# Mixer and MoE layer: pooled rows evicted ahead of two ada_w sums and a weight part, b_gu loaded and rounded later

**Profile.** One profiled execution on the slowest core, in us unless ns is written; L12 is line 12 of the kernel. 1 busy time (PEld: TensorE's weight loads), 2 busy tenths in 40 slices (PEclk: granted clock), 3 DMA queues, 4 the chain that ended last, 5 costly groups with the idle time before them and its releaser, 6 DMA issues.

```text
span 1193.0 us, 14717 instructions
## 1 busy us (share of the span) xinstructions
PE 1091.7 (92%) x5125; PEld 443.7 (37%) x5126; DVE 403.8 (34%) x664; ACT 195.7 (16%) x311; POOL 10.1 (1%) x13
## 2 busy tenths in 40 slices
PE   4999969799999999999999999999999999999996
PEld 1777557333333333333333333333333333333332
DVE  1665585522223233322222222222222222222225
ACT  4574233400000011000000000000000000100002
POOL 0010000000000000000000000000000000000000
PEclk9999989799999999999999999999999999999999
DMA  9997493879999999999999999999999997999993
GB/s 349 385 336 275 151 345 122 345 294 424 422 423 422 424 422 424 422 424 422 423 422 425 422 424 422 425 422 423 422 424 422 424 384 315 422 425 420 424 422 138
DMA packets 66857, 455.84 MB, mean 382 GB/s; under 512 B 7638, under 2 KB 8634, under 8 KB 18682
## 3 DMA queue, kind: packets, MB, share of 16 engines
q1 hardware_dynamic: 64416, 453.14, 92.6%
q10 hardware_dynamic: 2426, 2.49, 0.7%
HBM read 454.56 MB, written 1.05 MB: 382 GB/s over the span
## 4 chain that ended last, share of the span: by engine, by line
PE 50%; DMA 29%; DVE 9%; SPq 5%; ACT 4%; issue 2%; ACTq 0%; DVEq 0%
DMA ring<-in_w_gu 27%; PE ps L738 24%; PE ps L764 11%; PE ps L724 3%; SPq L331 3%; SPq L337 2%; DVE area L1412 2%; PE ps L511 1%; PE ps L513 1%; PE ps L512 1%; DVE area L1409 1%; DVE area L1406 1%; PE ps L749 1%; ACT area L1042 1%; DVE w_lo L1145 1%
## 5 line engine op out<-in xcount | busy, mean ns | idle before, releaser
L738 PE MATMUL ps<-ring,area 128*64 128x512 f32 x1848 | 422.3, 599 | 23.0 <-DMA ring<-in_w_gu 20.6
L1432 DVE TENSOR_TENSOR merged<-merged,ps 128x2048 f32<-128x2048 f32 x33 | 75.5, 2287 | 564.9 <-PE ps L724 564.9
L738 PEld LDWEIGHTS ps<-ring,area 128*64 128x64 f32 x1848 | 129.6, 137 | 305.6 <-issue 257.1
L764 PE MATMUL ps<-late,area 128*64 128x512 f32 x512 | 113.4, 595 | 5.2 <-ACT area L1046 5.2
L1042 ACT ACTIVATE area<-area 128x512 f32<-128x512 f32 x33 | 20.8, 630 | 564.3 <-DVE area L1406 564.3
L724 PE MATMUL ps<-ye,area 64*128 64x512 f32 x272 | 67.6, 615 | 0.7 <-ACT ye L1048 0.7
L1145 DVE TENSOR_TENSOR w_lo<-ring,w_hi 128x1024 fp32r<-128x1024 f32 x42 | 52.3, 1252 | 45.7 <-ACT w_hi L906 45.7
L764 PE MATMUL ps<-area 128*64 128x512 f32 x272 | 62.1, 598 | 5.6 <-ACT area L1046 5.6
L691 PE MATMUL ps<-x_sb,area 128*64 128x512 f32 x272 | 65.9, 606 | 0.8 <-DVE area L1386 0.8
L764 PEld LDWEIGHTS ps<-late,area 128*64 128x64 f32 x512 | 36.5, 137 | 71.8 <-issue 68.6
L738 PE MATMUL ps<-late,area 128*64 128x512 f32 x264 | 63.1, 598 | 0.0
(11 more groups left out here) (218 smaller groups left out, 884.8 us busy)
## 6 DMA issues: line engine op xcount, KB each, us to landing
ring<-in_w_gu SPq DMA_DIRECT2D x224, 1024.0 KB, 24.2
late<-in_w_dn SPq DMA_DIRECT2D x32, 2048.0 KB, 27.6
late<-in_w_gu SPq DMA_DIRECT2D x32, 1024.0 KB, 25.5
area<-in_w_dn SPq DMA_DIRECT2D x32, 1024.0 KB, 25.8
ring<-in_ada_w SPq DMA_DIRECT2D x24, 1024.0 KB, 8.3
const<-in_w_dn SPq DMA_DIRECT2D x16, 1024.0 KB, 25.8
vu<-in_w_dn SPq DMA_DIRECT2D x16, 1024.0 KB, 26.7
ring<-in_w_in SPq DMA_DIRECT2D x14, 1024.0 KB, 9.3
```

Of the source, the lines that this page charges most:

```text
L738: last = mm(o, xg[:, kk % 4, (kk // 4) * CAP:(kk // 4 + 1) * CAP], slot_at(at)[:, c0:c0 + BANK], start=False, stop=(kk == GU_UNITS - 1))
L764: last = mm(ps[CAP * h:CAP * h + CAP, DOWN, :], lhs, slot_at(at)[:, r * D + h * BANK:r * D + (h + 1) * BANK], start=(u == 0 and r == 0), s ...
L1432: V.tensor_tensor(yacc[:, :, :], yacc[:, :, :], ps[:, TURN:8, :].rearrange("p (t h) n -> p t (h n)", t=TT), ALU.add)\
```

**Starting point.**

| | before |
|---|---|
| median of 3 runs (lowest, highest) | 1196.63 us (1195.27, 1198.63) |
| profiled execution: time, span | 1194.74 us, 1193.0 us |
| PE busy | 1091.7 us, 92% |
| DVE busy | 403.8 us, 34% |
| ACT busy | 195.7 us, 16% |
| DMA | 455.84 MB, mean 382 GB/s |

**Computes.**

```python
mod = silu(c) @ ada_w + ada_b                        # 1024 x 6144; six vectors
h = rmsnorm(x, pre1_g) * (1 + scale1) + shift1
p = h @ w_in                                         # q, k, v, u, gates
attn = stick_breaking_attention(q, k, v)
pool = (windowed_mean(u) - u) @ pool_w               # per group, windows 2, 4, 8, 16
pool = (pool + pool_b) * pool_scale
merged = g_attn * (attn @ w_br_attn) + g_pool * (pool @ w_br_pool)
x = x + gate1 * rmsnorm(merged @ w_out, post1_g)
# mixture of experts, per chosen expert e:
gu = h2 @ w_gu[e] + b_gu[e]                          # b_gu: 32 x 2048
```

**Change tried.** ScalarE no longer issues b_gu's transfer right behind the small rows. It issues it once the seventh unit of ada_w's first third has arrived, and the three roundings and two rests, which stood ahead of the first weight part, stand among the parts 8 to 12 of w_in. Further on, VectorE evicts the pooled rows and makes their act_lo ahead of part 30 and of the sums 10 and 11; ScalarE makes their act_hi ahead of part 30; sums 12 and 13 go behind part 31.

```diff
@@ scalar
-            act.dma_start(bgu_sb[0:EXPERTS, :], b_gu[0]).then_inc(bgu_in, 16)
...
-            for part in range(3):
-                round_bias(part)
+            act.wait_ge(unit_in[unit_of("ada0", DB - 2) % RING], 16)
+            act.dma_start(bgu_sb[0:EXPERTS, :], b_gu[0]).then_inc(bgu_in, 16)
...
-            split_hi(*range(6, 10))
+            split_hi(*range(6, 8))
+            round_bias(0)
+            split_hi(8, 9)
             vu_block(1)
-            split_hi(*range(10, 14))
+            round_bias(1)
+            split_hi(*range(10, 12))
+            round_bias(2)
+            split_hi(12, 13)
             vu_block(2)
             early_loads()
...
             gate_block(6)
-            split_hi(30)
             act.wait_ge(s["poolT_ready"], 1)
             A(act_hi[:, 0:PB, :], poolT, ACT.Copy).then_inc(act_hi_ready, 1)
+            split_hi(30)
             split_hi(*range(31, 37))
@@ vector
-            for part in range(2):
-                bias_rest(part)
             mod_rows(0, 4)
...
             ada(0)
-            split_lo(8, 9)
+            split_lo(8)
+            bias_rest(0)
+            split_lo(9)
             ada(1)
-            split_lo(*range(10, 14))
+            split_lo(10)
+            bias_rest(1)
+            split_lo(*range(11, 14))
             ada(2)
...
             ada(8, 9)
-            split_lo(30)
-            ada(10, 11)
             dve.wait_ge(s["pool_done"], 1)
             for b in range(PB):
                 last = V.tensor_scalar(poolT[:, b, :], ps[:, 5 + b // 2, (b % 2) * SEQ:(b % 2 + 1) * SEQ],
...
             act_lo_from(5, poolT, 0, PB)
+            split_lo(30)
             mod_cols(1, 4)
             factor(1, 2 * DB, "post1_g", 0.0).then_inc(s["mod_ready"], 1)
+            ada(10, 11)
+            split_lo(31)
             ada(12, 13)
-            split_lo(31)
```

**Forecast.** VectorE was taken to set the pace where the change acts: filling 2.7 and 1.21 us of its idle time gives 3.9 us, less some tenths, b_gu's half zero; so 3.6 us below 1196.63 us, 1193.0 us, range 1190.5 to 1196.0.

**After the run.** The edit hardly moved the run time (-0.47%).

| | before | after |
|---|---|---|
| median (lowest, highest), 9 runs each | 1195.83 us (1193.62, 1198.63) | 1190.32 us (1188.01, 1192.90) |
| ratio, 95% interval | | 0.9953 (0.9943 to 0.9962) |
| profiled execution: time, span | 1194.74 us, 1193.0 us | 1191.83 us, 1190.1 us |

The change makes the kernel 5.6 us faster (1195.83 x 0.0047), with an interval of 4.5 to 6.8 us.

The account below looks back on a forecast made before the run.

Parts of the forecast that it names:

- the gain counted as zero: b_gu's half, its transfer out of the front and roundings among the w_in parts: gain and cost together taken as zero.
- TensorE's 7.45 us of waiting: Ahead of br_pool's first product, for the pooled rows' act_lo: it goes, but isn't the gain, as VectorE keeps its instructions.
- VectorE's idle time of 2.7 + 1.21 = 3.9 us: Idle from 141.05 us and ahead of the part at 162.14 us: both filled, 3.9 us less some tenths.
- The microsecond more that the prediction allowed for a kept clock: A shorter idle TensorE ahead of br_pool may keep its clock and give a microsecond more.
- b_gu's 0.26 MB gives ada_w about 0.7 us: At the front, moving b_gu's transfer out of its place gives the ada_w stream about 0.7 us.
- the roundings' cost: Among the w_in parts most of the roundings' time hides; ScalarE reaches the attention's first function some tenths late.
- The chain of round, rest and round: Strongest way to slower: 1.9 + 2.28 + 1.9 = 6.1 us wholly on ScalarE's path ahead of the attention, about 1199 us.
- the mixer's gain: Gain ahead of the experts, carried to the end in full because the expert stream starts with that work.

**Why the prediction was wrong.**

**The main cause.** The kernel is 5.6 us faster through two gains that add up. With the pooled rows' move alone it is 3.0 us faster (1.7 to 4.3), with b_gu's move alone 2.5 us (1.0 to 3.9). The prediction had the first and counted the second as zero; that put the time at 1193.0 us, and 1190.32 us fell 0.2 us below the range. Of the 2.7 us between the forecast and the time, 0.8 us lie in the start: the forecast set out from the median of three runs, 1196.63 us, and that of nine is 1195.83 us. From 1195.83 us the same gains would have given a range from 1189.7 us, with the time inside, so the miss of the range hangs on the start as well. The other 1.9 us don't: they are the gain counted as zero.

**What was right: the pooled rows.** Before, the rows of the pool branch waited on VectorE behind a weight part and two ada_w sums. The prediction said that not TensorE's 7.45 us of waiting, but only VectorE's idle time of 2.7 + 1.21 = 3.9 us would leave, since VectorE keeps all its work. From the pool products' start to the first product of the pool branch with its gates it was 42.65 us before and is 38.7 us after, and 38.7 us with this move alone: 4.0 us. Timed, that move alone gave 3.0 us, with the 4.0 us inside its interval. TensorE indeed starts br_pool at 148.8 us instead of 156.24 us, and most of that lead is lost to VectorE again, as foreseen. That this is VectorE's order and not the clock was tested by giving TensorE eight zero products in its idle time: the clock stayed at 1.00 instead of 0.50 in 154 to 160 us, the same distance became 42.0 us, and the kernel's time didn't change measurably (ratio 0.9992, 0.9977 to 1.0006). The microsecond more that the prediction allowed for a kept clock isn't seen: after the change the clock was 1.00 in that stretch, and the 4.0 us are VectorE's idle time but for 0.1 us.

**The step that failed: "Out of that place b_gu's 0.26 MB gives ada_w about 0.7 us ... I count this half as zero."** Moving b_gu's transfer away from the front was sized by its bytes over the rate, 0.7 us, and set off in full against the later roundings. Measured, the small rows land 2.0 us earlier (10.11 against 12.15 us), and the first w_in product comes at 34.55 instead of 36.94 us, 2.4 us earlier. Most of what b_gu costs is its form: 32 partitions of 8 KB. While it was under way, from 8 to 14 us, the DMA engines were busy to 94% or more but moved 299, 254 and 328 GB/s instead of 426, 430 and 414 with b_gu out of the way. Written to 128 partitions of 2 KB, at the same place in the order, the same bytes left the rate at 416 to 426 GB/s, the first w_in product came at 34.33 us, and the kernel was 3.0 us faster (1.7 to 4.4). The shortfall of before against 420 GB/s, (121 + 166 + 92) GB/s x 2 us = 0.76 MB, is 1.8 us of transfer. The traces give the same: from ScalarE's first read of x, which differs by 0.8 us between these executions, to the first w_in product it was 29.71 us before, 27.90 us with 128 partitions (1.8 us less) and 27.28 us after (2.4 us less). The 0.6 us between the last two are the bytes themselves, near the 0.7 us of the prediction; what it left out is the form's 1.8 us.

The Trainium skill, "SBUF — State Buffer", section "Door 1: The DMA port swizzle", says that a transfer's bandwidth depends on how many of SBUF's 16 DMA ports its partitions reach; by its table, partitions 0 to 31 reach eight of them. The trace agrees in direction: with b_gu on 32 partitions the engines moved 254 to 328 GB/s in all, with it on 128 partitions 416 to 426. That the other queue's transfers, the ada_w units, are held up with it is what the traces show: their packets of 8 KB took 0.46 to 0.71 us in the mean, from 9 to 13 us, and 0.31 us behind it or with b_gu on 128 partitions. As these packets are as large as those of the narrow b_gu, size alone doesn't slow them. That the ports are the reason is argued, not shown; which port is waited for isn't shown either.

**What was nearly right: the roundings' cost.** The prediction let ScalarE reach the attention's first function some tenths late. It is 0.9 us: the stretch from the first w_in product to it grew from 35.60 us to 36.46 us, and to 36.48 us with the roundings moved and the transfer left at the front. That last kernel showed no change of the whole (ratio 0.9993, 0.9980 to 1.0005). So of 2.4 us about 1.5 to 1.8 us pass on, less than the 2.5 us timed for b_gu's move alone, and inside its interval (1.0 to 3.9). The chain of round, rest and round that the prediction feared was 8.5 us long with the parts in between (57.87 to 66.39 us), but all but 0.9 us of it lay under TensorE's products.

**Why the profiled pair shows 2.9 us and the runs 5.6 us.** The two profiled executions don't lie at their medians: 1194.74 us is 1.1 us below 1195.83 us, and 1191.83 us is 1.5 us above 1190.32 us. In that of after, TensorE's granted clock fell in parts of 85 to 90 us (0.66 in the mean) and 199 to 204 us (0.74), where that of before had 1.00; the first spell took the 1.5 us that b_gu's move had brought up to there, since the pool products start at the same time in both. It stands behind a wait of 2.29 us of TensorE, and the same wait is 2.2 to 2.3 us long in all eight kernels profiled. From the product behind it to the pool products it is 45.52 us in three of them, where the clock stayed at 1.00 (before, b_gu's move alone, only the roundings moved), and 46.95 to 47.16 us in the other five, where it fell. The kernel with the pooled rows' move alone, whose front is that of before, is among the five, so moving b_gu isn't needed for the spell; with b_gu's move alone the lead was still 1.8 us at br_pool's first product (154.44 against 156.24 us). What decides whether the clock falls there, and how often it does in either kernel, isn't settled by one profile each.

**The rest of the forecast.** The prediction carried the mixer's gain to the end in full. From the experts' first accumulation (246.93 and 243.91 us) to the end of the span it is 946.1 and 946.2 us, so there it passes whole. Between the gated product and that accumulation the profiled lead fell from 3.9 to 3.0 us, with spells of lower clock at different places in the two executions (199 to 204 us in that of after alone).

**What to carry to other kernels.**

Ask of a transfer not only how many bytes it has but over how many partitions it is spread, and what shares the engines with it: 0.26 MB on 32 partitions held back a stream of 1 MB units by 2.4 us, and the same bytes on 128 partitions by about 0.6 us. Where an engine with a fixed order paces a stage, count its idle gaps that a reordering can fill; that, not the waiting of the engine behind it, is the gain. And where one profiled pair and the timed medians disagree by some microseconds, compare the granted clock stretch by stretch before the difference is believed.

**What the hardware showed.**

- A b_gu transfer of 32 partitions x 8 KB beside the ada_w stream: 254 to 328 GB/s in three stretches of 2 us, at a busy share of the DMA engines of 0.94 to 1.10. Beside the 422 GB/s of the stream alone that is 60 to 78%, so the busy share alone doesn't tell a healthy stream.
- One wait of 2.2 to 2.3 us on TensorE, near 84 us, was followed by a lower granted clock in five of eight profiles, and the stretch behind it was 1.4 to 1.6 us longer there.
- After the change the same narrow transfer, now under way from 28 to 30 us, slows the DMA again: 292 and 345 GB/s from 28 to 32 us, where before had 383 and 388. It costs the w_in products nothing that shows: from the first of them to the attention's first function it is 36.46 us, and 36.48 us with the transfer left at the front. Rates of after:

```profile
26.00:28.00 2.00, 1.59 (x10) 0.24 (x9) 0.00 (x0) 0.00 (x0) 0.00 (x0) 1.00 1.03 387
28.00:30.00 2.00, 1.09 (x11) 0.73 (x7) 0.69 (x1) 0.00 (x0) 0.00 (x0) 1.00 1.07 292
30.00:32.00 2.00, 2.00 (x8) 1.04 (x9) 1.56 (x5) 0.60 (x1) 0.00 (x0) 1.00 1.03 345
```

- Sixteen products of a plain f32 128x128 tile with 512 columns stand in the trace as 32 records in 13.90 us, so 0.87 us a product, at a granted clock of 1.00; the products of the rounded parts start 0.23 us apart at a granted clock of 1.00 (149.13, 149.36, 149.59 us after the change) and 0.43 us apart at 0.50 (157.23, 157.66, 158.08 us before).
